# Sample state update of an mLSTM: four products per state made two by stacking high and low parts in one contraction

## The edit

The update's contraction still has 128 partitions, but they are filled in another way. The sequences are taken in two groups of four (32 sample rows, a quadrant of the partitions). For a group, four quadrants hold key high with value high, key high with value low, key low with value high, and zeros. So one matmul for each 128 keys gives the three products, where there were two matmuls, and the fourth product (low times low) is left out. A mask picks one sequence's 8 rows in each quadrant. The quadrants are made once for each group, by four copies on ScalarE (`group_hi`) and two subtractions on VectorE (`group_lo`), and the masked keys by one ScalarE operation for each sequence (`key`), with no VectorE operation behind it. The sample rows are turned only once by TensorE, into the half of the partitions that belongs to the head's parity, and the users of sample rows read that half. GpSimd builds the mask and a doubled causal mask at the start, and clears the stacked tiles once.

```diff
+        parts = sb("parts", [P, 4, 4])
-            kvs = sb("kvs", [P, 2, DV + DK], F32, r)
-            v_hi = sb("v_hi", [P, DV], F32R, r)
-            v_lo = sb("v_lo", [P, DV], F32R, r)
+            kvs = sb("kvs", [P, DV + DK], F32, r)
+            v3 = sb("v3", [P, 2, DV], F32R, r)
+            k3 = sb("k3", [P, 2, DK], F32R, r)
...
+        def half_of(h):
+            return slice(NS * (h % 2), NS * (h % 2) + NS)
+        def quarter_of(h, g, n):
+            q = (2 * (h % 2) + g + n) % 4
+            return slice(q * GP, (q + 1) * GP)
...
+            link(pool.memset(parts[:, :, :], 1.0))
+            for n in range(4):
+                rows = slice(n * GP, (n + 1) * GP)
+                select(parts[rows, :, :], [[0, 4], [-TS, 4]], 1)
+                select(parts[rows, :, :], [[0, 4], [TS, 4]], -1, base=TS - 1)
+                link(pool.memset(parts[rows, (n + 1) % 4, :], 0.0))
...
-            def key_hi(h, b):
+            def group_hi(h, g):
+                act.wait_ge(drained_a, ACT_FILL["turn", h, 2])
+                act.wait_ge(kw_ok, 2 * h + 2)
+                if h:
+                    act.wait_ge(filled, FILL["upd", h - 1, 4 * g + 3])
+                src = quarter_of(h, g, 0)
+                act.activation(v3[src, g, :], kvs[src, 0:DV], ACT.Copy).then_inc(v3_hi_ok, 1)
+                act.activation(v3[quarter_of(h, g, 2), g, :], kvs[src, 0:DV], ACT.Copy).then_inc(v3_hi_ok, 1)
+                act.activation(k3[src, g, :], kvs[src, DV:], ACT.Copy).then_inc(k3_hi_ok, 1)
+                act.activation(k3[quarter_of(h, g, 1), g, :], kvs[src, DV:], ACT.Copy).then_inc(k3_hi_ok, 1)
+            def key(h, b):
+                g = b // 4
                 if b > 1:
                     act.wait_ge(filled, FILL["upd", h, b - 2])
-                act.activation(kwb[:, b % 2, :], kvs[:, h % 2, DV:], ACT.Copy,
-                               scale=seqmask[:, 2, 1 + b:2 + b]).then_inc(kwb_hi_ok, 1)
+                elif h:
+                    act.wait_ge(filled, FILL["upd", h - 1, NSEQ - 2 + b])
+                act.wait_ge(k3_ok, 2 * h + g + 1)
+                act.activation(kwb[:, b % 2, :], k3[:, g, :].bitcast(F32), ACT.Copy,
+                               scale=parts[:, (2 * h + g) % 4, b % 4:b % 4 + 1]).then_inc(kwb_ok, 1)
...
                 for c in range(CH):
                     split_o(CH * h + c + A_LEAD)
                     if c + 1 < NSEQ:
-                        key_hi(h, c + 1)
+                        key(h, c + 1)
+                    elif h + 1 < HEADS:
+                        key(h + 1, 0)
+                    if c == 1:
+                        group_hi(h, 1)
+                    if c == 6 and h + 1 < HEADS:
+                        group_hi(h + 1, 0)
...
-            def key_lo(h, b):
-                v.wait_ge(kwb_hi_ok, NSEQ * h + b + 1)
-                half = slice(NS, 2 * NS)
-                v.scalar_tensor_tensor(out=kwb[half, b % 2, :], in0=kvs[half, h % 2, DV:],
-                                       scalar=seqmask[half, 2, 1 + b:2 + b], in1=kwb[half, b % 2, :].bitcast(F32),
-                                       op0=ALU.mult, op1=ALU.subtract).then_inc(kwb_ok, 1)
+            def group_lo(h, g):
+                src = quarter_of(h, g, 0)
+                v.wait_ge(v3_hi_ok, 2 * (2 * h + g + 1))
+                v.tensor_tensor(v3[quarter_of(h, g, 1), g, :], kvs[src, 0:DV], v3[src, g, :].bitcast(F32),
+                                ALU.subtract).then_inc(v3_ok, 1)
+                v.wait_ge(k3_hi_ok, 2 * (2 * h + g + 1))
+                v.tensor_tensor(k3[quarter_of(h, g, 2), g, :], kvs[src, DV:], k3[src, g, :].bitcast(F32),
+                                ALU.subtract).then_inc(k3_ok, 1)
...
-                v.wait_ge(v_hi_ok, h + 1)
-                v.tensor_tensor(v_lo[:, :], kvs[:, p, 0:DV], v_hi[:, :].bitcast(F32), ALU.subtract).then_inc(v_lo_ok, 1)
-                key_lo(h, 0)
...
-                    if c + 1 < NSEQ:
-                        key_lo(h, c + 1)
...
+                    if c == 2:
+                        group_lo(h, 1)
+                    if c == 6 and h + 1 < HEADS:
+                        group_lo(h + 1, 0)
...
-                    for r in range(0, P, ROWS[i]):
-                        for n in range(4):
-                            turn(X[0][r:r + ROWS[i], n * P:(n + 1) * P], qkv[:, KT + 4 * h + n, tok(i)])
-                        for n in range(2):
-                            ins = turn(X[1][r:r + ROWS[i], n * P:(n + 1) * P], qkv[:, q + 2 + n, tok(i)])
+                    rows = slice(0, P) if i < 2 else half_of(h)
+                    for n in range(4):
+                        turn(X[0][rows, n * P:(n + 1) * P], qkv[:, KT + 4 * h + n, tok(i)])
+                    for n in range(2):
+                        ins = turn(X[1][rows, n * P:(n + 1) * P], qkv[:, q + 2 + n, tok(i)])
...
                     bank_free(("upd", h, c))
-                    pe.wait_ge(v_lo_ok, h + 1)
+                    pe.wait_ge(v3_ok, 2 * h + c // 4 + 1)
                     pe.wait_ge(kwb_ok, n + 1)
                     for t in range(2):
-                        for i, v2 in enumerate((v_hi, v_lo)):
-                            ins = pe.matmul(X[t][:, :], kwb[:, c % 2, t * P:(t + 1) * P], v2[:, :], start=i == 0, stop=i == 1)
+                        ins = pe.matmul(X[t][:, :], kwb[:, c % 2, t * P:(t + 1) * P], v3[:, c // 4, :], start=True, stop=True)
                     ins.then_inc(filled, 1)
```

More of the change, by code:

```diff
@@ L364, in build @@
         ez_ok = sem("ez_ok")
-        v_hi_ok = sem("v_hi_ok")
-        v_lo_ok = sem("v_lo_ok")
-        kwb_hi_ok = sem("kwb_hi_ok")
+        v3_hi_ok = sem("v3_hi_ok")
+        v3_ok = sem("v3_ok")
+        k3_hi_ok = sem("k3_hi_ok")
+        k3_ok = sem("k3_ok")
         kwb_ok = sem("kwb_ok")
@@ L592, in _ @@
             link(pool.memset(causal_s[:, :], 0.0))
-            select(causal_s[:, :], [[1, NS]], -1, fill=NEG)
-            select(causal_s[:, :].rearrange("p (b t) -> p b t", t=TS), [[-TS, NSEQ], [0, TS]], 1, fill=NEG)
+            for at in (0, NS):
+                rows = slice(at, at + NS)
+                select(causal_s[rows, :], [[1, NS]], -1, fill=NEG)
+                select(causal_s[rows, :].rearrange("p (b t) -> p b t", t=TS), [[-TS, NSEQ], [0, TS]], 1, fill=NEG)
+            link(pool.memset(parts[:, :, :], 1.0))
[4 more added lines that the diff above has]
+                link(pool.memset(parts[rows, (n + 1) % 4, :], 0.0))
             link(pool.memset(seqmask[:, :, :], 0.0))
@@ L693, in _ @@
                 pool.dma_start(O["m_sample"][0].rearrange("b h -> h b"), mnew[:, 1:]).then_inc(outs, 16)
+            pool.wait_ge(filled, FILL["cols", 0, 0])
+            link(pool.memset(v3[:, :, :].bitcast(F32), 0.0))
+            link(pool.memset(k3[:, :, :].bitcast(F32), 0.0))
             def weigh_keys(h):
                 pool.wait_ge(drained, FILL["turn", h, 2])
-                kp, ks = kvp[:, :, DV:], kvs[:, h % 2, DV:]
+                kp, ks = kvp[:, :, DV:], kvs[half_of(h), DV:]
                 pool.tensor_tensor(kp, kp, cols[:, 1:4:2, h].unsqueeze(2).broadcast_to([P, 2, DK]),
                                    ALU.mult).then_inc(kw_ok, 1)
-                pool.tensor_scalar(ks, ks, cols[:, 5, h:h + 1], None, ALU.mult).then_inc(kw_ok, 1)
+                pool.wait_ge(kw_ok, 2 * h + 1)
+                pool.tensor_scalar(ks, ks, cols[half_of(h), 5, h:h + 1], None, ALU.mult).then_inc(kw_ok, 1)
+                pool.wait_ge(kw_ok, 2 * h + 2)
             def head_squares(h):
@@ L895, in prep @@
                     act.wait_ge(filled, FILL["turn", h, i])
-                    dst = kvp[:, i, 0:DV] if i < 2 else kvs[:, p, 0:DV]
-                    act.activation(dst, X[0][:, :], ACT.Copy).then_inc(drained_a, 1)
+                    if i < 2:
+                        act.activation(kvp[:, i, 0:DV], X[0][:, :], ACT.Copy).then_inc(drained_a, 1)
+                    else:
+                        act.activation(kvs[half_of(h), 0:DV], X[0][half_of(h), :], ACT.Copy).then_inc(drained_a, 1)
                 elif i == TT:
@@ L903, in prep @@
                     act.activation(eb[:, 0:384], eb[:, 0:384], ACT.Exp).then_inc(eb_exp, 1)
-                    act.activation(eb[0:NS, 384:448], eb[0:NS, 384:448], ACT.Exp).then_inc(eb_exp, 1)
+                    act.activation(eb[half_of(h), 384:448], eb[half_of(h), 384:448], ACT.Exp).then_inc(eb_exp, 1)
             slab(S_QKV + 7, None, {i + 1: (lambda i=i: prep(0, i)) for i in range(TT + 1)})
@@ L947, in _ @@
             state_hi(0)
+            group_hi(0, 0)
+            key(0, 0)
             for h in range(HEADS):
@@ L950, in _ @@
                     samples_kept(h - 1)
[L951 to L955, removed]
                 for c in range(CH):
@@ L1248, in prep @@
                     v.wait_ge(filled, FILL["turn", h, i])
-                    dst = kvp[:, i, DV:] if i < 2 else kvs[:, p, DV:]
-                    v.tensor_copy(dst, X[1][:, 0:DK]).then_inc(drained, 1)
```

(29 more changed lines are left out.)

## The program it belongs to

```
kw    = kc * w_k[..., None]
C_new = decay[..., None, None] * C + jnp.einsum('bhjk,bhjv->bhkv', kw, vc)
```

## Where the time went without the edit

| what | value |
|---|---|
| time, median of 3 runs | 2513.19 us (2511.82 to 2520.63) |
| profiled execution: time, span | 2512.49 us, 2510.7 us |
| granted TensorE clock, mean of the span | 0.995 |
| TensorE, VectorE, ScalarE, GpSimd busy, whole span | 99%, 49%, 35%, 19% |
| head 0 of the stage, 1230 to 1289 us: TensorE, VectorE, ScalarE busy | 59.00, 43.16, 25.72 us of 59 |
| head 1, 1289 to 1348 us | 57.53, 49.65, 26.32 us of 59 |
| head 2, 1348 to 1407 us | 57.52, 49.85, 26.84 us of 59 |
| head 3, 1407 to 1466 us | 57.07, 52.28, 28.50 us of 59 |

### Its profile

How to read it: one execution, slowest core, us unless ns; L and a number is a source line. 1 busy time by engine, 2 the same in 40 slices (tenths; PEclk the granted TensorE clock), 3 DMA queues, 4 the chain that set the end, 5 groups by cost and what they waited for, 6 DMA issues and landing times.

```text
span 2510.7 us, 43928 instructions
## 1 busy us (share of the span) xinstructions
PE 2482.0 (99%) x16639; PEld 2437.6 (97%) x16639; DVE 1222.6 (49%) x1411; ACT 889.4 (35%) x1025; POOL 484.8 (19%) x603
## 2 busy tenths in 40 slices
PE   9999999999999999999999999999999999999998
PEld 8999999999999999999888889999999999999997
DVE  6644444444444455444578885544444444444443
ACT  5333333233333333323344453333233333323332
POOL 5430022012102232210011122221022012102221
PEclk9999999999999999999999999999999999999998
DMA  6544444444444444555466664544444444445442
GB/s 191 150 148 151 151 150 147 148 149 150 150 150 147 148 150 135 144 149 151 137 207 208 204 198 155 151 149 149 148 149 151 150 148 148 149 149 147 141 151 90
DMA packets 197127, 385.04 MB, mean 153 GB/s; under 512 B 12053, under 2 KB 12165, under 8 KB 196645
## 3 DMA queue, kind: packets, MB, share of 16 engines
q1 hardware_dynamic: 196780, 383.88, 50.0%
q0 software_dynamic: 272, 0.14, 0.0%
HBM read 361.78 MB, written 22.64 MB: 153 GB/s over the span
## 4 chain that ended last, share of the span: by engine, by line
PE 93%; DVE 5%; DMA 1%; issue 0%; SPq 0%; ACT 0%; ACTq 0%
PE G L1478 29%; PE G L1479 29%; PE G L1480 29%; DVE w_lo L1031 1%; PE X L1738 1%; PE X L1746 1%; DVE cst L1401 1%; PE X L1464 1%; PE X L1701 1%; DMA vrow<-in_mlstm_head_norm 1%; DVE kwb L1326 0%; DVE sqt L1290 0%; PE X L1463 0%; PE X L1585 0%; DVE c_lo L1320 0%
## 5 line engine op out<-in xcount | busy, mean ns | idle before, releaser
L1031 DVE TENSOR_TENSOR w_lo<-w_raw,w_hi 128x1024 fp32r<-128x1024 f32 x648 | 827.8, 1280 | 1173.1 <-ACT w_hi L755 1169.9
L755 ACT ACTIVATE w_hi<-w_raw 128x1024 fp32r<-128x1024 f32 x608 | 645.2, 1062 | 1312.9 <-PE G L1480 1294.0
L1478 PE MATMUL G<-op_hi,w_hi 128*128 128x320 f32 x2816 | 874.5, 311 | 2.2 <-DVE w_lo L1031 1.5
L1480 PE MATMUL G<-op_hi,w_lo 128*128 128x320 f32 x2816 | 869.1, 309 | 0.0
L1479 PE MATMUL G<-op_lo,w_hi 128*128 128x320 f32 x2816 | 869.0, 309 | 0.0
L1478 PE MATMUL G<-a_hi,w_hi 128*128 128x320 f32 x2368 | 731.2, 309 | 2.7 <-DVE a_lo L1308 2.5
L1480 PE MATMUL G<-a_hi,w_lo 128*128 128x320 f32 x2368 | 730.2, 308 | 0.0
L1479 PE MATMUL G<-a_lo,w_hi 128*128 128x320 f32 x2368 | 730.2, 308 | 0.0
L1478 PEld LDWEIGHTS G<-op_hi,w_hi 128*128 128x128 f32 x2816 | 528.4, 188 | 9.9 <-issue 5.7
L1479 PEld LDWEIGHTS G<-op_lo,w_hi 128*128 128x128 f32 x2816 | 528.5, 188 | 2.5 <-issue 1.0
L1480 PEld LDWEIGHTS G<-op_hi,w_lo 128*128 128x128 f32 x2816 | 528.4, 188 | 0.0
(11 more groups left out here) (263 smaller groups left out, 1025.7 us busy)
## 6 DMA issues: line engine op xcount, KB each, us to landing
w_raw<-in_ffn_w_up SPq DMA_DIRECT2D x256, 512.0 KB, 3.7
w_raw<-in_ffn_w_down SPq DMA_DIRECT2D x256, 512.0 KB, 3.8
w_raw<-in_mlstm_w_in SPq DMA_DIRECT2D x96, 512.0 KB, 3.8
w_raw<-in_mlstm_w_out SPq DMA_DIRECT2D x32, 512.0 KB, 4.5
cst<-in_state_mlstm_C SPq DMA_DIRECT2D x24, 512.0 KB, 4.0
out_C_sample<-cst SPq DMA_DIRECT2D x24, 512.0 KB, 3.1
w_raw<-in_pool_w SPq DMA_DIRECT2D x8, 512.0 KB, 10.3
w_raw<-in_state_mlstm_C SPq DMA_DIRECT2D x8, 512.0 KB, 4.0
```

Source lines behind the costliest of these rows:

```text
L755: act.activation(w_hi[:, c % RING], w_raw[:, c % RING], ACT.Copy).then_inc(w_hi_ok, 1)
L1031: v.tensor_tensor(w_lo[:, slot], w_raw[:, slot], w_hi[:, slot].bitcast(F32), ALU.subtract).then_inc(w_lo_ok, 1)
L1478: pe.matmul(G[:, m, 0:T], w_hi[:, slot, t, w], hi[:, k, :], start=first and t == 0, stop=False)
L1480: ins = pe.matmul(G[:, m, 0:T], w_lo[:, slot, t, w], hi[:, k, :], start=False, stop=last and t == CK - 1)
```

## A guess before measuring

TensorE was taken to bound the kernel where the change acts, VectorE close behind. Update matmuls 14.7 us and turning 4.9 make 19.6, less 3 written off, about 16.6 us saved: 2496.5 us, between 2490 and 2504.

## Timing with the edit

The kernel now needs 0.51% less time.

| | time, us |
|---|---|
| before | 2513.19 (median of 9 runs) |
| after | 2500.93 (median of 9 runs) |
| after / before | 0.9949, 95% interval 0.9932 to 0.9967 |
| profiled execution after: time, span | 2500.25, 2498.5 |

The change saves 12.3 us, 0.49%.

What follows compares the result with a forecast made beforehand.

Steps and rivals of the forecast that it cites:

- the new work ahead of the first head: Start of the kernel: only GpSimd's masks were named, as short and needed late; the first group's copies and subtractions got no cost.
- The passes: State update on TensorE: 64 of 128 update matmuls go, at 0.23 us each, 14.7 us saved if all on the path.
- sets the pace: Chunks 3 and 4 and most of the last head: VectorE gains only 0.49 us a chunk; about 3 us written off.
- VectorE's relief: VectorE loses low parts, some 19 us, and gains 9.4 us of pairs; about 2.9 us less at the change of heads.
- The strongest way to the other side: Chunks 1, 2 and 6: new ScalarE and VectorE groups delay the weights' low parts; most saving lost, about 2508 us.
- The turning: Sample rows on TensorE: half of 24 passes go, 1.2 us of 2.45, four times, 4.9 us saved.
- matmuls that read half of the partitions: TensorE's matmuls reading sample rows on 64 partitions: the prediction has no term for them and gave no cost.

## Afterwards

### Why the prediction was right in its direction, with a saving a third too high

The forecast was 2496.5 us, 16.6 us saved, with 2490 to 2504 as its range; 12.3 us were saved (2500.93 us). By the medians that is 0.49%, just inside the half per cent to which it gave 0.15, where 0.82 stood on more; the interval of the ratio, 0.33 to 0.68%, reaches to both sides. The main cause is the one that it named: 64 update matmuls less on TensorE. With each update matmul issued twice in the changed kernel, everything else left as changed, the time was that of the kernel before (ratio 1.000, 0.998 to 1.002), and from the turning of the first head's sample rows to the end the trace grew by 10.0 us, of the 12.9 that the change had saved there. The other 2.9 us are what is left of further gains behind further costs; that these nearly cancel is luck, as the prediction had priced neither VectorE's gain nor the costs at the first head and of the narrower matmuls.

**Step that failed: the new work ahead of the first head was not priced.** The prediction looked for places where the new groups of copies and subtractions could hurt only inside the heads, and found slack there. It did not ask where the very first group stands in VectorE's list: ahead of the first head's denominators, for which TensorE waits. With the two subtractions there, 1.1 us, that wait was 2.42 us where it had been 1.47, and behind it TensorE ran at a granted clock of 0.50, the 1.2 GHz level, for 5.7 us in one trace and at 0.72 over 6 us in another. With these two instructions moved behind the denominators the wait was 1.20 us, the clock stayed at 1.00, the way from the turning of the sample rows to the first head's chunk 1 took 39.96 us where it had taken 44.22 and 42.70, and the kernel took 2496.51 us beside 2500.36 for the unchanged one on the same chip. So 2.7 to 4.3 us are lost at this place, most of what is missing from the forecast. The Trainium skill ("TensorE: Matmul & The Clock Gate", section "Part 1: The HAM clock gate (the "warmup" mystery)") describes two levels of the clock, 1.2 and 2.4 GHz, with the lower one after idling; the granted clock of 0.50 behind the wait agrees. The same page ("Architectural detail: the array is 16× 32×32, not 1× 128×128") says that VectorE's queue is strictly first in, first out. The order of VectorE's rows ahead of that wait agrees: the two subtractions, which serve an update that TensorE starts at 1233.11 us, ran before the denominators for which it waited until 1220.15 us.

**The passes: right cause, too large.** 64 passes at 0.23 us are 14.7 us, and the prediction wrote off about 3 us of all TensorE's saving. They gave back 10.0 with VectorE relieved. By heads, the passes issued twice made the first head's stretch 3.7 us longer (eight passages of 0.46, all of it), the next two 2.8 and 2.6. The last head, from its chunk 1 to its chunk 7, took 33.95 us with the doubled passes and 33.10 in the trace of the changed kernel in which the clock stayed up there: 0.9 of 2.8 us. (In its other trace, 34.52 us, 3.4 us of that head ran at a granted clock of 0.50.) The last head is paced by something else, as the chain that ended last in the changed kernel shows (start, duration, what):

```profile
1433.78 0.50 ACT kwb L958
1434.30 1.28 ACT L936
1435.59 0.48 ACT sqt L936
...
1436.56 1.49 DVE qkv L1343 x3
1438.08 1.42 DVE w_raw L1450 x2
```

and TensorE's next start behind it (timeline):

```profile
1440.67 0.50 PE L1789 MATMUL X<-w_hi,qz 128*128 128x512 f32 x1 [2.15 <-DVE w_lo L1367]
```

A table load and a square root on ScalarE, the head norm on VectorE behind it, the state's update and the next state's low part: TensorE waits 2.15 us for that. (The chain itself goes on from the state's update to a load of weights.) In the prediction's words VectorE "sets the pace" there, and gives half a microsecond for a chunk; the head's six chunks gained 1.8 us (33.10 for 34.92) in that trace.

**VectorE's relief: expected as help that keeps pace, in fact a gain of its own.** The prediction let VectorE follow TensorE and put no sum on it. From the first head's chunk 1 to the last head's chunk 7 the kernel before took 225.75 us. With only the 32 low parts of keys left out of it, TensorE unchanged, it was 4.4 us less. With only the second pass left out and VectorE unchanged, it was 7.2 less, though 3.4 us of the last head ran at the lower clock; where VectorE is relieved as well, the passes make 8.5 to 9.8 (220.10 us with each issued twice, 211.60 in the changed kernel, 210.26 with the two subtractions moved). The strongest way to the other side, that the saving would be lost to ScalarE's and VectorE's new groups, did not come about: ScalarE was busy 13.8 us longer over the span (903.2 for 889.4 us), and still the first head's stretch kept all of the passes.

**The turning: mis-sized.** Half of the instructions is not half of the time: 24 passes took 2.45 us and 12 take 1.52, so 0.93 us for a head and 3.7 in all, where the prediction had 4.9.

**A term at nothing: matmuls that read half of the partitions.** Two of TensorE's places for each head now read the sample rows on 64 partitions instead of 128, and the prediction gave them no cost. Each holds TensorE up by 0.3 us (the rows stand in the last section): 1.8 us for the three heads in the stretch above.

With these the heads' account closes, by an estimate from the rows: passes 9.8, relief 4.4 and turning 2.8, less 1.8, are 15.2 us. The kernel with the two subtractions moved gained 15.5 there in its second trace; the changed kernel gained 14.15, with the stretch at the lower clock in its last head.

**What stays open.** In the changed kernel the stretch from the turning to chunk 1 of the first head took 44.22 and 42.70 us in two executions with the same wait; how far the clock falls differs from one execution to the next. In the same two the wait in the last head was 2.15 and 1.29 us, and one chunk of the second head took 6.93 and 8.16 us; why these differ was not tried.

### What to carry to other kernels

Work that is cut from a busy engine is worth its full time only in the stretches that this engine paces: split the saving by stage, and look in each for the chain that stays when the cut is made. And when a change adds set-up work, price its first instance, at the head of each engine's in-order list, apart from the ones in the steady state: there it has nothing to hide behind, and it may stand ahead of an instruction that the bounding engine waits for.

### What the runs showed of the hardware

The clock fell after a short idle time. Behind TensorE's wait ahead of the first head it fell in all three traces in which that wait was 2.42 us (0.50, 0.50 and 0.72), in one of three in which it was 1.47 us (0.68), and in neither of two in which it was 1.20 us. So 1.1 us on VectorE cost TensorE 2.7 and 4.3 us (42.70 and 44.22 for 39.96 us). In the last head it fell behind waits of 2.15 and 2.44 us, and not behind waits of 0.7 to 1.3 us. The length of the idle time alone does not decide it: a wait of 2.14 us at 1479.74 us in the changed kernel was followed by no fall, and in one trace the clock fell at 1389.0 us with no wait over 0.6 us in the 5 us ahead of it.

A contraction over half of the partitions is not cheaper. The matmul of the sample rows before the change on 128 partitions (timeline, start and duration), and the third state matmul behind it:

```profile
1290.11 1.02 PE L1732 MATMUL X<-kvs,ST 128*128 128x512 f32 x2
...
1291.43 0.39 PE L1738 MATMUL X<-c_hi,qz 128*128 128x512 f32 x1
```

and after the change on 64:

```profile
1288.88 1.12 PE L1783 MATMUL X<-kvs,ST 64*128 64x512 f32 x2
...
1290.50 0.39 PE L1789 MATMUL X<-c_hi,qz 128*128 128x512 f32 x1
```

From the one start to the other it is 1.62 us for 1.32: 0.3 us longer for a head. The second place is the denominators' matmul of the sample scores, before (128 partitions, then the next matmul):

```profile
1276.88 0.38 PE L1669 MATMUL X<-ST,one 128*128 128x128 f32 x2
1277.10 0.33 PE L1670 MATMUL X<-ST,one 128*128 128x64 f32 x2
1277.27 0.61 PE L1672 MATMUL X<-qn,one 128*128 128x64 f32 x4
```

and after (64 partitions):

```profile
1275.67 0.38 PE L1718 MATMUL X<-ST,one 128*128 128x128 f32 x2
1275.98 0.43 PE L1719 MATMUL X<-ST,one 64*128 64x64 f32 x2
1276.35 0.66 PE L1722 MATMUL X<-qn,one 128*128 128x64 f32 x4
```

From the first start to the third it is 0.68 us for 0.39: 0.3 us again. The Trainium skill ("TensorE: Matmul & The Clock Gate", section "Why this matters for your kernels") says that a single matmul over 32 partitions takes the time of one over 128; the trace, with 64 partitions, agrees that nothing is gained, and shows a small loss besides. VectorE is alike: the low part of 32 partitions by 512 took 683 ns, that of 128 by 512 686 ns. So stacking by quadrants saves VectorE time only by the number of instructions (8 low parts of keys where there were 32), not by the time of each.
